# A three-part transformer program: score steps among query products, output units among attention steps, joined token products in the recurrence

**Profiler page.** The page is one execution under the profiler, slowest core; times in us unless marked ns, Lnnn a source line. Parts: engine busy times, 40 slices in busy tenths (PEclk is TensorE's granted clock), DMA queues, the critical chain, the costliest instruction groups (busy, mean ns, idle before and its releaser), DMA issues.

```text
span 2858.0 us, 49355 instructions
## 1 busy us (share of the span) xinstructions
PE 2699.9 (94%) x18666; PEld 2198.0 (77%) x18666; DVE 1089.3 (38%) x1601; ACT 625.5 (22%) x1183; POOL 1783.9 (62%) x1827
## 2 busy tenths in 40 slices
PE   8999988988887999999999999889999999999998
PEld 7888877767775788888888888668888878777677
DVE  3333043874454543311533303555333123123344
ACT  2111034423432211101211102433111011354211
POOL 6777667773321577776677776656777746645565
PEclk9999989989998999999999999999999989999998
DMA  4333313210000233333233332332333323322212
GB/s 137 95 96 97 97 42 89 74 57 4 4 4 9 72 91 95 96 96 96 71 96 95 96 96 82 120 128 74 96 95 96 96 73 85 89 63 67 76 42 80
DMA packets 116797, 226.03 MB, mean 79 GB/s; under 512 B 13088, under 2 KB 13856, under 8 KB 115616
## 3 DMA queue, kind: packets, MB, share of 16 engines
q1 hardware_dynamic: 114624, 209.46, 26.1%
q10 hardware_dynamic: 2016, 14.22, 1.4%
HBM read 221.53 MB, written 2.10 MB: 78 GB/s over the span
## 4 chain that ended last, share of the span: by engine, by line
PE 72%; DVE 7%; issue 3%; ACT 2%; POOL 2%; DMA 0%; DVEq 0%; POOLq 0%; ACTq 0%; SPq 0%
PE bank L222 18%; PE bank L224 17%; PE bank L223 17%; PE bank L320 2%; PE bank L1205 1%; PE bank L1159 1%; PE bank L240 1%; PE bank L1220 1%; PE bank L241 1%; DVE acc L316 1%; PE bank L244 1%; POOL turn_a L1903 1%; PE bank L2155 1%; PE bank L353 1%; PE bank L2146 1%
## 5 line engine op out<-in xcount | busy, mean ns | idle before, releaser
L209 POOL TENSOR_TENSOR w_lo<-w_raw,w_hi 128x512 fp32r<-128x512 f32 x778 | 1044.3, 1342 | 763.3 <-PE bank L224 635.5
L222 PE MATMUL bank<-x_hi,w_hi 128*128 128x512 f32 x1936 | 768.9, 397 | 7.4 <-DVE x_lo L2107 3.1
L224 PE MATMUL bank<-x_hi,w_lo 128*128 128x512 f32 x1936 | 761.6, 393 | 0.0
L223 PE MATMUL bank<-x_lo,w_hi 128*128 128x512 f32 x1936 | 756.7, 391 | 0.0
L214 POOL TENSOR_SCALAR w_hi<-w_raw 128x512 fp32r<-128x512 f32 x778 | 571.7, 735 | 4.8 <-DMA w_raw<-weights 4.8
L222 PEld LDWEIGHTS bank<-x_hi,w_hi 128*128 128x128 f32 x1936 | 365.7, 189 | 87.6 <-POOL w_lo L209 4.3
L224 PEld LDWEIGHTS bank<-x_hi,w_lo 128*128 128x128 f32 x1936 | 365.4, 189 | 84.4
L223 PEld LDWEIGHTS bank<-x_lo,w_hi 128*128 128x128 f32 x1936 | 365.6, 189 | 80.2 <-issue 0.2
L583 DVE TENSOR_TENSOR f<-bank,rstd 128x512 f32<-128x512 f32 x88 | 56.7, 686 | 597.0 <-PE bank L224 589.1
L222 PE MATMUL bank<-mid_hi,w_hi 128*128 128x512 f32 x704 | 277.5, 394 | 0.9 <-POOL w_lo L209 0.9
L224 PE MATMUL bank<-mid_hi,w_lo 128*128 128x512 f32 x704 | 276.0, 392 | 0.0
(11 more groups left out here) (413 smaller groups left out, 3507.9 us busy)
## 6 DMA issues: line engine op xcount, KB each, us to landing
w_raw<-weights SPq DMA_DIRECT2D x778, 256.0 KB, 2.6
ada_w<-ada_in ACTq DMA_DIRECT2D x8, 1536.0 KB, 7.0
h<-xT SPq DMA_DIRECT2D x4, 512.0 KB, 6.8
out<-f SPq DMA_DIRECT2D x8, 256.0 KB, 2.2
mask_b<-mask_b_in ACTq DMA_DIRECT2D x1, 640.0 KB, 4.8
spread<-spread_in SPq DMA_DIRECT2D x1, 512.0 KB, 8.1
window<-window_in ACTq DMA_DIRECT2D x1, 512.0 KB, 3.6
masks<-masks_in SPq DMA_DIRECT2D x1, 320.0 KB, 7.8
```

The lines of the kernel that those rows point to most:

```text
L209: pool.tensor_tensor(w_lo[:, (n - 1) % RW, :], w_raw[:, (n - 1) % RS, :], w_hi[:, (n - 1) % RW, :].bitcast(F32), ALU.subtract).then_inc(w_ ...
L222: pe.matmul(outs[m], w_hi[:, s, c], hi, start=first, stop=False)
L223: pe.matmul(outs[m], w_hi[:, s, c], lo, start=False, stop=False)
L224: done = pe.matmul(outs[m], w_lo[:, s, c], hi, start=False, stop=last)
```

**Starting point.**

| | before |
|---|---|
| median of 3 runs | 2859.89 us (2857.84 to 2863.56) |
| profiled execution, its own time | 2859.86 us |
| its span | 2858.0 us |
| TensorE busy (matmul) | 2699.9 us, 94% |
| VectorE, ScalarE, GpSimd busy | 1089.3, 625.5, 1783.9 us |
| recurrence, 622 to 893 us: TensorE busy | 224.71 of 271 us |
| attention steps, 1817 to 1903 us: TensorE busy | 65.64 of 86 us, granted clock 0.88 |
| modulation sum over one 128x3072 tile, VectorE | 3.41 us |
| ends of the output norms: sum of squares on VectorE (L316), mean of 63 | 997 ns |

**Computes.**

```python
h = h + 0.5 * rms_norm(swiglu(rms_norm(h, g[0]), w_in, w_out), g[1])   # likewise g[4], g[5]
h = h + rms_norm(m, g[3])                    # m: time mix (layer 0), attention (layer 1)

def step(S, inp):                            # time mix, per head, 64 x 64 state
    r_t, w_t, k_t, v_t, kk_t, b_t = inp
    sa = jnp.einsum('bhij,bhj->bhi', S, -kk_t)
    S = S * w_t[:, :, None, :] + sa[..., None] * b_t[:, :, None, :] + v_t[..., None] * k_t[:, :, None, :]
    return S, jnp.einsum('bhij,bhj->bhi', S, r_t)

q = (xq @ w_q + b_q).reshape(B, NB, BLOCK, KV_HEADS, GROUP, ATT_HEAD)      # attention, blocks of 128
s = jnp.einsum('bnqkgd,bnskd->bnkgqs', q, kb) * (ATT_HEAD ** -0.5)         # a block and the one before it
s = jnp.where(valid, s, MASK_VALUE)
p = jax.nn.softmax(jnp.concatenate([s, sink], axis=-1), axis=-1)[..., :-1]
o = jnp.einsum('bnkgqs,bnskd->bnqkgd', p, vb)                              # then o @ w_o + b_o

mod = c @ w_ada[l] + b_ada[l]                # second block: 1024 -> 3072, one row
```

**Patch.**

- The first three score steps are issued among the last six units of the query products; the queries of tiles 4 to 7 are finished by VectorE at the third iteration, and their bias is added by ScalarE.
- The first four units of the output product are issued among the last steps of the attention, after an iteration's turn and values.
- The modulation weights get two buffers, and each of their eight sums is done in quarters, one quarter in each iteration. Their last products are taken among the first products of the next block instead of all at the norm.
- In the recurrence gain and query share one product of double width (gq), gift and own another (go), each for one half of the quad at a time. The state of the first chunk comes from a link of its own (link 0) instead of two scaled copies. Buffers move so that the operands of a joined product lie at one distance.
- In every output norm squares 6 and 7 are summed by TensorE instead of VectorE, and one product that nobody reads remains of the eight ahead of the sums.

```diff
@@ -384,7 +384,9 @@
             pe.wait_ge(f_ready, s.h0 // 2 + 4)
-            unread(8)
+            unread(1)
+            for k in s.post.summed:
+                sum_square(pe, s.post, k, bank[s.post_at][0])
             norm_sums(pe, s.post, bank[s.post_at][0])
@@ -467,7 +469,7 @@
                 self.read0, self.mid0 = 4 * FB * number, FT * number
-                self.pre, self.post = Norm(KT, ODD), Norm(KT)
+                self.pre, self.post = Norm(KT, ODD), Norm(KT, (6, 7))
                 self.after = after
@@ -478,6 +480,10 @@
                         sum_square(pe, s.pre, k, bank[s.pre_at][0])
+                        if s.after is not None and k < 3:
+                            done = ada_products(pe, 12 + 4 * k, 16 + 4 * k)
+                            if k == 2:
+                                done.then_inc(ada_ready, 1)
                         continue
@@ -1048,8 +1055,8 @@
 
-        FILL = {(1, 0): [("gain", -1)], (1, 1): [("gift", -1)], (1, 2): [("query", -1)], (1, 3): [("own", -1)],
-                (2, 0): [("mak_mrk", 0, 0)], (2, 1): [("link", -1, 1), ("g_vt", -1)], (2, 2): [("g_mean", -2)], (2, 3): [("link", -1, 2), ("mak_mrk", 0, 1)],
+        FILL = {(1, 0): [("gq", -1, 0)], (1, 1): [("gq", -1, 1)], (1, 2): [("go", -1, 0)], (1, 3): [("go", -1, 1)],
+                (2, 0): [("mak_mrk", 0, 0), ("link", -1, 0)], (2, 1): [("link", -1, 1), ("g_vt", -1)], (2, 2): [("g_mean", -2)], (2, 3): [("link", -1, 2), ("mak_mrk", 0, 1)],
                 (3, 0): [("mrb", 0)], (3, 1): [("link", -1, 3)], (3, 2): [("a_tok", 0), ("g_bonus", -1)], (3, 3): [("link", -1, 4)],
@@ -1148,16 +1159,19 @@
 
-            def tokens(banks, m, products):
-
-                for u in two:
-                    for q in four:
-                        for n, product in enumerate(products):
-                            for p in two:
-                                for j in two:
-                                    lhs, rhs = product(u, p, j, q)
-                                    done = pe.matmul(banks[p][half(j), chunk(4 * u + q)], lhs, rhs, start=n == 0, stop=n == len(products) - 1)
+            def tokens(banks, u, products):
+
+                for q in four:
+                    for n, (left, right) in enumerate(products):
+                        for p in two:
+                            for j in two:
+                                c = (8 * u + slot(j, q)) * CH
+                                done = pe.matmul(part_out(banks[p], j, q), left(p, j, q), right[half(p), 0:2, c:c + CH],
+                                                 start=n == 0, stop=n == len(products) - 1)
                 return done
+
+            def part_out(o, j, q):
+                return o[half(j), q * P:(q + 1) * P].rearrange("p (w t) -> p w t", w=2)
 
@@ -1230,26 +1244,22 @@
                     done.then_inc(*cp.tell(*st))
-                elif name == "gain":
-                    pe.wait_ge(*cv("solve", m, 1))
-                    pe.wait_ge(*ca("solve", m, 1))
-                    tokens(one, m, [lambda u, p, j, q: (solved[half(p), u, slot(j, q), CH:], b_tok[half(p), u, slot(j, q), :])]).then_inc(*cp.tell(*st))
-                elif name == "gift":
-                    tokens(other, m, [lambda u, p, j, q: (k_tok[half(p), u, slot(j, q), :], values(m, u, p, j, q)),
-                                      lambda u, p, j, q: (b_tok[half(p), u, slot(j, q), :], solved[half(p), u, slot(j, q), 0:CH])]).then_inc(*cp.tell(*st))
-                elif name == "query":
-                    pe.wait_ge(*cv("gain", m, 1))
-                    tokens(one, m, [lambda u, p, j, q: (solved[half(p), u, slot(j, q), CH:], mrb[half(p), u, slot(j, q), :])]).then_inc(*cp.tell(*st))
-                elif name == "own":
-                    pe.wait_ge(*ca("gift", m, 1))
-                    tokens(other, m, [lambda u, p, j, q: (values(m, u, p, j, q), mrk[half(p), u, slot(j, q), :]),
-                                      lambda u, p, j, q: (solved[half(p), u, slot(j, q), 0:CH], mrb[half(p), u, slot(j, q), :])]).then_inc(*cp.tell(*st))
+                elif name == "gq":
+                    u = st[2]
+                    pe.wait_ge(*cv("solve", m, u))
+                    pe.wait_ge(*ca("solve", m, u))
+                    tokens((one, other)[u], u, [(lambda p, j, q: solved[half(p), u, slot(j, q), CH:], beside)]).then_inc(*cp.tell(*st))
+                elif name == "go":
+                    u = st[2]
+                    pe.wait_ge(*cv("gq", m, u, 3))
+                    tokens((one, other)[u], u, [(lambda p, j, q: values(m, u, p, j, q), keys_own),
+                                                (lambda p, j, q: solved[half(p), u, slot(j, q), 0:CH], beside)]).then_inc(*cp.tell(*st))
                 elif name == "mak_mrk":
...
                     else:
-                        pe.wait_ge(*(ca("g_vt", m - 1, 1) if u else cv("query", m - 1, 1)))
+                        pe.wait_ge(*(ca("g_vt", m - 1, 1) if u else ca("go", m - 1, 0, 3)))
                     for q in four:
@@ -1287,19 +1297,18 @@
                     c = st[2]
-                    if c == 1:
+                    if c == 0:
                         if m:
                             pe.wait_ge(*cv("y", m - 1, 1, 1))
-                        pe.wait_ge(*ca("gift", m, 2))
-                        pe.wait_ge(*cv("gift", m, 0))
+                        pe.wait_ge(*ca("go", m, 1, 3))
                     else:
...
                         for j in two:
-                            pe.matmul(z_bank[j][half(j), chunk(u)], ident[half(j), half(j)], k_arr[half(j), 2 * m + u, chunk(c)],
-                                      start=u == 0, stop=False, skip_group_check=True)
-                    for u in two:
+                            done = pe.matmul(z_bank[j][half(j), chunk(u)], k_arr[half(j), 2 * m + u, chunk(c)], ident[half(j), half(j)],
+                                             start=u == 0, stop=c == 0, skip_group_check=True)
+                    for u in two if c else ():
                         for j in two:
@@ -1471,14 +1480,10 @@
                             act.activation(turned[half(1 - p), u, :, half(p)], eight(x_bank[1 - p][half(1 - p), :]), ACT.Copy).then_inc(*ca.tell(*st, p))
-                elif name == "gift":
-                    for p in two:
-                        act.activation(pair_chunks(k_arr, m, p), by_tile(other[p][:]), ACT.Copy).then_inc(*ca.tell(*st, p))
-                    act.wait_ge(*ca("gift", m, 0))
-                    act.activation(state[:, 0, 1, :], k_arr[:, 2 * m, 0:CH], ACT.Copy, scale=fac[:, 2 * m, 0:1]).then_inc(*ca.tell(*st, 2))
-                elif name == "own":
-                    for p in two:
-                        act.activation(pair_chunks(a_arr, m, p), by_tile(other[p][:]), ACT.Copy).then_inc(*ca.tell(*st, p))
+                elif name == "go":
+                    u = st[2]
+                    for n, (w, p) in enumerate((w, p) for w in two for p in two):
+                        act.activation(pair_chunks((k_arr, a_arr)[w], 2 * m + u, p), part((one, other)[u][p], w), ACT.Copy).then_inc(*ca.tell(*st, n))
                 elif name in ("a_tok", "b_tok", "k_tok"):
@@ -1533,21 +1538,18 @@
                         dve.tensor_copy(flat(solved[:, u, 4:8, :]), (one, other)[u][1][:]).then_inc(*cv.tell(*st, u))
-                elif name == "gain":
-                    for p in two:
-                        dve.tensor_tensor(pair_chunks(s_arr, m, p), by_tile(one[p][:]), mask(EYE, 4), ALU.add).then_inc(*cv.tell(*st, p))
-                elif name == "gift":
-                    dve.wait_ge(*ca("gift", m, 0))
-                    dve.tensor_scalar(state[:, 1, 1, :], k_arr[:, 2 * m + 1, 0:CH], fac[:, 2 * m + 1, 0:1], None, ALU.mult).then_inc(*cv.tell(*st, 0))
-                elif name == "query":
-                    for p in two:
-                        dve.tensor_tensor(pair_chunks(r_arr, m, p), by_tile(one[p][:]), pair_chunks(r_arr, m, p), ALU.add).then_inc(*cv.tell(*st, p))
+                elif name == "gq":
+                    u = st[2]
+                    for n, (w, p) in enumerate((w, p) for w in two for p in two):
+                        o = pair_chunks((s_arr, r_arr)[w], 2 * m + u, p)
+                        eye = masks[:, EYE:EYE + 1, :].to_broadcast([P, 4, CH])
+                        dve.tensor_tensor(o, part((one, other)[u][p], w), o if w else eye, ALU.add).then_inc(*cv.tell(*st, n))
                 elif name == "mak_mrk":
...
                         both = masks[:, 7:9, :].rearrange("p (a w) t -> p a w t", a=1).to_broadcast([P, 4, 2, CH])
-                        dve.tensor_tensor(mrk_mak[:, :, c:c + 4 * CH].rearrange("p w (q t) -> p q w t", t=CH),
+                        dve.tensor_tensor(keys_own[:, 1:3, c:c + 4 * CH].rearrange("p w (q t) -> p q w t", t=CH),
                                           (one, other)[u][j][:].rearrange("p (q w t) -> p q w t", w=2, t=CH), both, ALU.mult).then_inc(*cv.tell(*st, j))
@@ -1759,46 +1765,58 @@
 
```

(120 more changed lines are left out.)

22 lines of the change are left out of this document (11 added, 11 removed).

**Effect.** Change in run time: -0.45%.

The changed kernel took 2850.40 us (median of 6 runs, 2846.87 to 2854.28) beside 2864.11 us for the kernel before (6 runs): ratio 0.9955, 95% interval 0.9941 to 0.9969, so 13.7 us between the medians, or 0.45% by the ratio, faster. The two profiled executions differ by less: spans of 2858.0 and 2849.4 us. Two executions of one program differ by some us here, so sizes of whole parts are taken from the timed runs, and the traces say where in a part the time went.

What follows compares the result with a forecast made beforehand. TensorE was taken to bound the kernel nearly everywhere, so only its starved time could be won: 6 + 5 + 1.5 + 5 + 1 = 18.5 us, giving 2841 us, range 2826 to 2854.

Steps and rivals of the forecast that it cites:

- Recurrence: Token products: halving their count at double width brings TensorE nothing; fewer hand-overs against one more link and smaller evictions win 1 us.
- Squares: End of six output norms: squares 6 and 7 on TensorE take away about 0.9 us each, 5 us in all.
- Fillers: Output norms: the dropped filler products cost nothing unless the clock falls.
- Attention: Attention and the modulation products behind its norm: 12.5 us faster, from terms of 6, 5 and 1.5 us.
- The first turn: Attention's start: score steps among query products let VectorE's chain run beside them, about 2.6 us staying in front; 6 us won.
- The steps and output units: Attention, 1830 to 1900 us: quartered modulation sums shorten a wait and four output units fill gaps; 5 of 13 us won.
- The modulation products: Behind the norm: eight instead of twenty products there, worth 1.5 us after the later twelve are paid.
- The forecast's way to a loss: Attention: early output units find no split weights, every quad waits 3 us for four evictions; 2868 us, slower given 0.04.

**Why the prediction was right in its range and wrong in its parts.**

The forecast was 2841 us from 2859.89, 18.5 us faster; 13.7 us were measured, within the stated range. The parts were off both ways, and the sum came within the range by luck, because errors cancelled.

**The main cause of the measured gain: TensorE no longer runs out of instructions in the recurrence's token products.** With the recurrence part alone the kernel took 2852.27 us beside 2863.69, ratio 0.9964 (0.9949 to 0.9978). With nothing changed in it but each 128-wide product split into two 64-wide ones it took 2869.06 us (1.0022), 16.8 us more. Of the other parts, timed alone, the attention won 4.4 us and the norms lost 3.1, neither clear of no difference.

In the kernel before TensorE pauses 0.6 to 2.0 us in the middle of stages that hold no wait. In the token products 10 of 11 pauses (13.3 us) end 1.29 to 1.53 us after a 16,384-byte packet of instructions has landed, and in the changed kernel one such pause of 0.65 us is left; in all stages of the recurrence 20.1 us of such pauses became 5.6 us. Between two such pauses TensorE's entries in the trace, nearly all weight loads and products, number exactly 256 or a multiple of 256. With the products split again 16.4 us of pauses were there, with the joined ones alone 3.9. Of the 16.8 us, 8.8 are idle time in three of the four quads; another 9.8 there are busy time, nearly all of which the lower granted clock can account for, and that the pauses lowered the clock is not shown. The Trainium skill's page "Runtime: NRT & Kernel Launch", section "Instruction fetch mechanics", has instructions fetched in 16 KiB blocks by a queue of the sequencer's own; the packet size agrees. It also says the fetch is hidden by the issue rate; outside the recurrence the traces agree (neither kernel has such a pause of over 0.5 us there), and in the narrow products the measured pauses decide against it.

**Recurrence, forecast 1 us, measured 11.4.** The step was: narrow products take 19 ns each and wide ones 34, so halving the count at double width brings TensorE nothing. The busy time bears it out (160.3 and 159.9 us over three quads), though not the 34 ns, which came from products of another stage: the joined ones took 38 ns (192 in 7.26 us). By the forecast's own two figures the joined ones would have won some 3 us over four quads, so "nothing" was not what they gave. The step failed because it priced products by busy time alone. The pauses stood in the same chain of waits, 1.0 to 1.7 us each under "issue", and the sum had no term for them. The remaining changes of this part (one more link, smaller evictions, earlier starts) bring nothing by themselves: with the split products they are all there, and that kernel is 5.4 us slower than before.

**Squares, forecast 5 us faster, measured 3.1 us slower when done alone** (2866.79 us, ratio 1.0009, 0.9996 to 1.0021). The step was that moving squares 6 and 7 to TensorE takes VectorE's last sum, 0.9 us, out of each output norm. But the chain of waits shows only who came last. ScalarE's three scaled copies (1.73 us), 1.28 us at the root and the root itself were ready nearly as late as the old sum, so in the changed kernel the norm is ready, counted from the last product, 0.10 to 0.16 us sooner in three of the six (4.45 to 4.34 us for one) and at most 0.01 us in two. Only at the end of the time mix it is 0.86 us. With this part alone the norm at the attention's end even came 1.1 us later (6.10 instead of 5.04 us).

**Fillers, forecast free unless the clock falls.** They are not free. Dropping seven of eight and nothing else cost 6.2 us (2865.18 us, ratio 1.0022, 1.0013 to 1.0032). Fillers were dropped at five of the six norms; two of these are ready 0.8 us later, because the sums over the partitions then run at a clock of 0.50 and take 1.86 and 1.87 instead of 1.05 us. At the end of the third block the wide products run at a granted clock of 0.57 instead of 0.87 and take 1.88 instead of 1.25 us. At the end of the fourth block their clock is 0.81 to 1.00 in the four kernels with eight fillers and the squares on VectorE, and 0.50 in the three with one filler. The Trainium skill's page "TensorE: Matmul & The Clock Gate", section "What's actually happening", has the array at 1.2 GHz when idle and at 2.4 GHz when busy. With fewer fillers the trace agrees. With the squares moved to TensorE and all eight fillers kept in front it does not: TensorE is busy without a break at the end of the third block, and the clock is 0.50 in the wide products all the same. That kernel took 2869.12 us, 10.1 us more than before: the fillers then delay the sums that end the wait, 1.7 us in sum over the six norms, 2.5 us more go behind the third block, and the rest stays open. What exactly lets the clock fall at this place stays open.

**What the delay sets off was not in the forecast at all.** In the changed kernel 0.6 to 0.9 us lost between the reciprocal and the first update puts the next block's additions on VectorE against GpSimd's weight splits, where each takes up to 1.79 instead of 0.69 us; TensorE then waits for them. Behind two of the norms (the ends of the time mix and of the third block) 2.6 and 2.4 us of what had been won were given back in that way.

**Attention, forecast 12.5 us with its tail, measured 4.4 when done alone** (2859.29 us, ratio 0.9990, 0.9979 to 1.0002). The three terms, from the traces:

- The first turn, forecast 6 us: it comes 3.2 us sooner (31.8 instead of 35.0 us behind the norm). The forecast took VectorE's chain away and stopped there. The next in line was GpSimd, which works in order: the last split of a weight unit and then 3.08 us of diagonals.
- The steps and output units, forecast 5 us: 2.6 us from the first to the twelfth turn, and nothing from there to the last output product (66.1 and 66.3 us). From turn 5 on TensorE still idles 2.3 to 3.5 us before every second turn. VectorE waits for ScalarE's `x_hi`, which stands behind the exponentials in ScalarE's order, as the waits of the kernel after show (who waited for whom: us, times, longest):

```profile
DVE x_lo L1906 <- ACT x_hi L1842: 16.2, 8, 3.6
```

- The modulation products, forecast 1.5 us won: 1.9 us lost between the norm and the next. The forecast took the x20 of the 4.06 us before for twenty products, eight of which would stay. The profile counts each product twice, so they were ten, and eight (x16) still stand behind the wide norm, for 3.21 us. The other twelve are paid at some 0.79 us for four among the first products of the next block:

```profile
1945.77 3.21 PE bank L1712 x16
...
1953.70 0.79 PE bank L1712 x8
```

The forecast's way to a loss, output units that starve for split weights among the last steps, did not come: TensorE is busy for 10.00 of 10 us there.

The parts timed alone sum to 11.4 + 4.4 - 3.1 = 12.7 us, beside 13.7 for the whole.

**What to carry to other kernels.**

Where an engine issues very short instructions back to back, look for pauses inside stages that hold no wait, set them beside the packets of the instruction queue, and count the instructions from one pause to the next; fewer, wider products can then win time though the busy time stays. Before pricing the removal of a chain's last link, find the end of every other engine that the next step needs, in-order queues included, for that one is next. A filler product is worth keeping only where it delays nothing. A start half a microsecond late can cost another one and a half if it puts VectorE's two-input operations beside GpSimd's.

**What the runs showed of the hardware.**

- A stretch of fixed code took 29.5 to 29.6 or 31.3 us from the first update of `f` to the next norm (once 30.5), by when it started (for instance 31.16 less 1.52, and 33.80 less 2.47 us); 0.1 us sooner lost as much as 0.7 us later.
